# Encoder layer on one core: merge's router work tile by tile, TopK rounds moved, last stage with norms two tiles ahead

## The diff under test

In merge the loop is gone, and all chunks are written out in one order. `tail(c-1)` is taken apart by token tile b and laid behind single up tiles: turn(b) behind up tiles 0 and 2, route(b) behind 1 and 3, peak(b) (maximum and Exp) behind 2 and 4, share(b) behind 3 and 5, late(b) behind 4 and 6. `out` goes by single token tiles, so each has its add and its norm together. For the last chunk these steps run one token tile after the other. Of the sample rounds ten stand in merge's last chunk: one behind the last low half, four more ahead of `out`'s adds, three behind the first norm, two behind the second. Ten rounds are left for the experts' stage.

In the last stage the loop is gone too, the step is a single tile: gate(t, 0), turn(t+1), gate(t, 1), norm(t+2), close(t). x has three buffers; `l_xn` lies in memory of the gathered rows (`spare`), and ACT's Square of the norm writes to it instead of to `l_sig`.

```diff
-        def walk(split, up, tail, out, late, loop):
+        def walk(split, up, out, turn, route, peak, share, late, rounds):
+            def tail(c, ft):
+                if ft in (0, 2):
+                    turn(c, ft // 2)
+                if ft in (1, 3):
+                    route(c, ft // 2)
+                if ft in (2, 4):
+                    peak(c, ft // 2 - 1)
+                if ft in (3, 5):
+                    share(c, (ft - 3) // 2)
+                if ft in (4, 6):
+                    late(c, ft // 2 - 2)
             split(0)
-            up(0)
-            split(1)
-            out(0)
-            with loop(1, LAST) as c:
-                up(c)
-                tail(c - 1)
-                split(c + 1)
-                out(c)
-                late(c - 1)
...
+            for c in range(CHUNKS):
+                for ft in range(FT):
+                    up(c, ft)
+                    if c:
+                        tail(c - 1, ft)
+                    rounds(c, "up", ft)
+                if c < LAST:
+                    split(c + 1)
+                rounds(c, "between", 0)
+                for b in range(2):
+                    out(c, b)
+                    rounds(c, "out", b)
+            for b in range(2):
+                turn(LAST, b)
+                route(LAST, b)
+                peak(LAST, b)
+                share(LAST, b)
+                late(LAST, b)
+        ROUNDS = {(LAST, "up", 7): 1, (LAST, "between", 0): 4, (LAST, "out", 0): 3, (LAST, "out", 1): 2}
...
+            def rounds(c, where, n):
+                count = ROUNDS.get((c, where, n), 0)
+                if count:
                     for b in range(2):
                         dve.wait_ge(S2["aff_out"][b], LAST)
+                    top.some(dve, count)
...
-def stage_ple(core, w_gate, ahead):
+def stage_ple(core, w_gate, ahead, spare):
+    XB = 3
-        x = sb("l_x", [P, 2, D])
-        xn = sb("l_xn", [P, 2, D])
+        x = sb("l_x", [P, XB, D])
+        xn = spare[:, :, :].rearrange("p k c -> p (k c)").rearrange("p (b d) -> p b d", b=2)
...
-            with loop(0, H - 1) as i:
-                for b in range(2):
-                    gate(i, b, 0)
-                    turn(i + b, 1 - b)
-                    gate(i, b, 1)
-                    close(i, b)
-                    norm(i + 1, b)
...
+            for t in range(NT):
+                gate(t, 0)
+                if t + 1 < NT:
+                    turn(t + 1)
+                gate(t, 1)
+                if t + 2 < NT:
+                    norm(t + 2)
+                close(t)
...
+            def load(t):
+                if t >= XB:
+                    sp.wait_ge(S2["res"][(t - XB) % 2], (t - XB) // 2 + 1)
+                sp.dma_start(x[:, t % XB, :], core.x_res[rows(t), :]).then_inc(x_in[t % XB], 16)
...
+            for t in range(NT):
+                if t + XB < NT:
+                    load(t + XB)
+                store(t)
...
+            def norm(t):
+                b, i = t % 2, t // 2
+                act.wait_ge(x_in[t % XB], 16 * (t // XB) + 16)
+                if i:
+                    act.wait_ge(S2["tr"][b], i)
+                act.activation(xn[:, b, :], x[:, t % XB, :], ACT.Square, accum_out=st[:, b, 0:1]).then_inc(S2["sq"][b], 1)
```

More of the change, by code:

```diff
@@ new lines, in turn, with route @@
+            def turn(c, b):
+                pe.wait_ge(S["const"], 32)
+                pe.wait_ge(S2["xn"][b], c + 1)
+                for k in range(KT):
+                    last = pe.transpose(ps[:, 2 + 2 * b + k // 4, (k % 4) * P:(k % 4 + 1) * P], xn[:, b, k * P:(k + 1) * P],
+                                        core.ident[:, :])
+                last.then_inc(S2["tr"][b], 1)
+            def route(c, b):
+                pe.wait_ge(S2["xt"][b], c + 1)
+                pe.wait_ge(S2["aff_out"][b], c)
+                for k in range(KT):
+                    last = pe.matmul(ps[:, 6 + b, 0:E], xt[:, k * P:(k + 1) * P], w_r[:, k, :], start=(k == 0), stop=(k == KT - 1))
+                last.then_inc(S2["rt_mm"][b], 1)
@@ L1651, in _, with late @@
+            def late(c, b):
+                pe.wait_ge(S2["aff"][b], c + 1)
+                pe.transpose(ps[0:E, 6 + b, P:2 * P], lg[:, b, 1, :], core.ident[:, :]).then_inc(S2["aff_tr"][b], 1)
+            walk(skip, up, out, turn, route, skip, skip, late, skip)
         @block.scalar
@@ L1702, in late @@
[L1702 to L1707 removed]
+                b, use = ft % 2, c * (FT // 2) + ft // 2
+                if ft + 1 < FT:
+                    gate(c, ft + 1)
+                act.wait_ge(S2["sum"][b], use + 1)
+                if ft == 0:
+                    act.wait_ge(S2["out"][1], c)
@@ L1709, in _, with late @@
+            def late(c, b):
+                act.wait_ge(S2["aff_tr"][b], c + 1)
+                act.activation(aff[:, ds(c * CW + b * P, P)], ps[0:E, 6 + b, P:2 * P], ACT.Copy).then_inc(S2["aff_out"][b], 1)
+            walk(split, up, out, turn, skip, peak, skip, late, skip)
         @block.vector
@@ L2352, in close @@
                 act.activation(st[:, b, 6:7], st[:, b, 5:6], ACT.Sqrt).then_inc(S2["rt2"][b], 1)
-            def product(tiles):
-                for t in tiles:
-                    ahead.keep(act, t, PRODUCT_BANKS)
-            walk(norm, turn, product, gate, close, act.Fori)
+            walk(norm, turn, product, skip, close)
         @block.vector
```

349 lines of the change are left out of this document (141 added, 208 removed).

## What the kernel has to compute

```python
merged = sigmoid(gate_a) * (attn @ w_attn_up) + sigmoid(gate_l) * (gla @ w_gla_up)
x = x + merged @ w_out
tok = rms_norm(x, g_moe)
aff = softmax(tok @ w_router)            # 16 experts
gate, idx = top_k(aff.T, C)              # C = tokens / 8, per group of tokens
x = x + scatter_add(expert_swiglu(tok[idx]) * gate)
x = x + sigmoid(rms_norm(x, g_ple) @ w_ple_gate) * (p @ w_ple_proj)
y = rms_norm(x, g_final)
```

## Where the time went without the edit

| | |
|---|---|
| median of 3 runs | 2477.1 us (2476.11 to 2477.12) |
| the profiled execution | 2476.66 us |
| its span, first to last instruction | 2475.1 us, 34081 instructions |
| mean granted clock of TensorE | 0.944 of 2.4 GHz |
| busy: PE, DVE, ACT, POOL | 2202.5, 901.7, 654.7, 179.8 us |
| merge, last stage | about 976 to 1308.6 us, 2258 to 2475.1 us |

### Its profile

How to read it: one execution, slowest core, us unless ns; L and a number is a source line. 1 busy time by engine, 2 the same in 40 slices (tenths; PEclk the granted TensorE clock), 3 DMA queues, 4 the chain that set the end, 5 groups by cost and what they waited for, 6 DMA issues and landing times. The chain is left out here.

```text
span 2475.1 us, 34081 instructions
## 1 busy us (share of the span) xinstructions
PE 2202.5 (89%) x14162; PEld 1941.4 (78%) x14162; DVE 901.7 (36%) x1643; ACT 654.7 (26%) x1187; POOL 179.8 (7%) x258
## 2 busy tenths in 40 slices
PE   5995978999999997799973999999999999999776
PEld 5995864555788776788862999999999999996554
DVE  4203654444385785533376111111111111113344
ACT  4210224554333433333311111111111111114333
POOL 0111110000000000010000000000011000000000
PEclk9998988999999998999885999999999999999888
DMA  3212311111313314533216677777777677671111
GB/s 137 97 65 86 107 57 28 22 22 22 122 56 103 99 64 137 171 122 124 102 43 238 223 238 265 243 249 265 257 243 255 234 252 262 227 245 50 51 51 51
DMA packets 195815, 352.05 MB, mean 142 GB/s; under 512 B 21440, under 2 KB 72768, under 8 KB 194272
## 3 DMA queue, kind: packets, MB, share of 16 engines
q1 hardware_dynamic: 177296, 286.24, 33.9%
q0 software_dynamic: 18384, 63.84, 8.0%
HBM read 295.57 MB, written 54.44 MB: 141 GB/s over the span
## 5 line engine op out<-in xcount | busy, mean ns | idle before, releaser
L2068 PE MATMUL ps<-e_x,e_raw 128*128 128x160 f32 x4096 | 560.4, 300 | 0.0
L2068 PEld LDWEIGHTS ps<-e_x,e_raw 128*128 128x128 f32 x4096 | 558.0, 191 | 0.5
L2068 PE MATMUL ps<-e_h,e_raw 128*128 128x160 f32 x2048 | 296.8, 300 | 0.0
L2068 PEld LDWEIGHTS ps<-e_h,e_raw 128*128 128x128 f32 x2048 | 281.6, 191 | 0.9
L2173 ACT ACTIVATE aff_hidden<-ps 128x160 f32<-128x160 f32 x128 | 38.8, 303 | 495.0 <-PE ps L2068 495.0
L158 PE MATMUL ps<-act_hi,w_hi 128*128 128x512 f32 (+1 forms) x384 | 144.6, 376 | 6.3 <-DVE w_lo L308 4.3
L2193 DVE TENSOR_TENSOR aff_hidden<-ps,aff_hidden 128x160 f32<-128x160 f32 x128 | 41.6, 325 | 285.2 <-ACT aff_hidden L2173 285.2
L868 PE MATMUL ps<-a_p,v_ones 128*128 128x512 f32 (+1 forms) x288 | 140.2, 569 | 0.0
L159 PE MATMUL ps<-act_lo,w_hi 128*128 128x512 f32 (+1 forms) x384 | 138.8, 361 | 0.0
L160 PE MATMUL ps<-act_hi,w_lo 128*128 128x512 f32 (+1 forms) x384 | 138.4, 360 | 0.0
L2201 DVE TENSOR_SCALAR e_y_s<-ps,gate_s 128x256 f32<-128x256 f32 x64 | 30.9, 483 | 272.5 <-PE ps L2118 272.5
(11 more groups left out here) (282 smaller groups left out, 3754.9 us busy)
## 6 DMA issues: line engine op xcount, KB each, us to landing
e_raw<-in_w_gate_e SPq DMA_DIRECT2D x32, 2048.0 KB, 7.9
e_raw<-in_w_up_e SPq DMA_DIRECT2D x32, 2048.0 KB, 12.2
e_raw<-in_w_down_e SPq DMA_DIRECT2D x32, 2048.0 KB, 8.5
w_raw<-in_w_blk SPq DMA_DIRECT2D x10, 1024.0 KB, 5.0
w_raw<-fm_scratch SPq DMA_DIRECT2D x80, 128.0 KB, 3.8
w_raw<-in_w_blk SPq DMA_DIRECT2D x16, 512.0 KB, 4.9
fm_scratch<-gate_out POOLq DMA_DIRECT2D x32, 256.0 KB, 2.3
tm_scratch<-m_x POOLq DMA_DIRECT2D x50, 128.0 KB, 2.0
```

The costliest lines, as they stand in the source:

```text
L2068: last = pe.matmul(ps[:, bank, 0:CAP], raw[slot][:, k, cols], src[:, k, :], start=(k == 0), stop=(k == KT - 1))
```

## Measured

The kernel now needs 3.2% less time.

The changed kernel takes 2397.81 us (median of four runs, 2396.54 to 2399.4) against 2477.11 for the kernel before (four runs): a ratio of 0.968, interval 0.9664 to 0.9697. The forecast was 2396.4 with a range of 2388 to 2410. The profiled execution took 2399.4 us with a span of 2397.7, 77.4 us less than the span before.

What follows compares the result with a forecast made beforehand. The last stage was held bound by PE's waits for `l_xn`, merge by PE's order, the rounds after it by DVE. Gains of 67.7 + 10.65 - 1.4 + 3.75 = 80.7 us took 2477.1 to 2396.4 us, range 2388 to 2410.

Steps and rivals of the forecast that it cites:

- The term of 67.7 us: Last stage, first to last sigmoid: norm ahead of close makes tiles PE-bound at 11.80 us, 173.0 becoming 105.3 us.
- The ring of DVE and ACT: Last stage, new order: the chain of DVE and ACT work per tile, put at 11.2 us, under PE's 11.80.
- The first rival: Last stage paced by DVE and ACT, 12.5 us a tile with one more table load: 2402.7 us, chance 0.15.
- (a): Merge, ahead of each `out`: PE waits 2.35 us for the low half of the last `up` tile.
- (b): Merge, ahead of each chunk's first route: PE waits 1.1 us for the product and ACT's copy.
- the step at 54.35: Merge chunks 1 to 3: PE work of 50.9 us plus two waits, against 58.0 before; gain 10.65 us in all.
- The second rival: Merge's router slots still cost the clock, about 3.4 us in each of four chunks: 2410.0 us, chance 0.08.
- Last chunk: Merge's last chunk: 16.8 us less up to `out`, 18.2 more from there to the stage's end; loss 1.4 us.
- Tenth round: Ten TopK rounds instead of nine before merge's end, leaving less exposed behind it: gain 3.75 us.
- Rivals 3, 4 and 5: Last stage unchanged, 2464.1 (0.02); merge's table loads on the path, 2411.8 (0.05); fetching straight code, 2482 and more (0.01).

Runs made afterwards that it cites:

- The fillers: Matmuls of no use added to the changed kernel's merge: nine ahead of the low-half wait, four ahead of each first route, 2392.86 us; the nine alone, 2398.04 us.
- the second set of runs: The changed kernel run once more, unchanged, as base for the runs beside it: 2399.12 us, ratio 0.9686.

## Review

### Why the prediction was right, and where it was not

**Last stage, right.** The term of 67.7 us measured 67.8: tiles of 11.77 us against 11.80, nine of them 105.2 us against 105.3. The ring of DVE and ACT was put at 11.2 us, 0.6 under PE; the trace has 0.45 to 0.53 us of slack on both. The first rival (12.5 us a tile) did not come in, and the run with the norm put back shows the order to be the cause.

**Merge steps, mechanism right, one term missed.** Waits (a) and (b) were put at 2.35 and 1.1 us and measured 2.15 and 1.02; the step at 54.35, and it is 54.0 where the clock holds. The step that failed is the one that let wait (a) and the first route go without a price in clock. The second rival had the place at wait (b) and not the one at wait (a), and its price of 3.4 us per chunk was that of a longer fall. The trace has up to two falls a chunk of 1.5 to 1.6 us each, five in the three steps: 162.0 + 5 x 1.55 = 169.8, which is what was measured. The gain was 3.9 us instead of 10.65 in this execution, 6.9 in the next one of the same kernel and 10.0 in the one with the merge alone. The fillers show the place at wait (a) as a cause, and make the one behind the first route likely.

**Last chunk, right to about 1 us.** To `out` 32.1 us against 32.6, from there 58.6 against 59.1; as forecast the second tile goes through alone for 10 us at the end (1290.9 to 1300.9). That this order left 6.5 us to be had stood in the working, and wasn't drawn as a conclusion.

**Tenth round, right in the sum, no gain by itself.** The wait for `t_posf` fell by 3.7 us as forecast. But the same round is also in the 59.1 us of the last chunk, with the opposite sign. The sum is right, and the round nets to nothing, as the runs with nine and eleven show; it should not have been written down as a gain of 3.75 us. What the sum left out is the gather behind it: it took 1.7 us longer, since it now meets the weight loads. The prediction named nobody behind `t_posf`; POOL's gather is what stands there.

**Rivals 3, 4 and 5** did not come. ACT's busy time per step rose from 19.0 to 22.6 us, three table loads more, with PE at 54.0 us a step when the clock held. The Trainium skill's page "ScalarE: Activation LUTs", section "Table sets: the hidden batching unit", asks to batch activation calls by set. The trace does not bear that out as a cost on this path: ACT has over 30 us of idle time in a step. The straight code brought 9 more instruction packets (about eight were estimated), and neither in the three steps nor in the last stage does PE's list of waits show a stop for them:

```profile
q8 instruction: 113, 1.85, 0.3%
```

**The rest** is the 4.2 us upstream. Of the three differences (6.8 lost in the steps, 1.7 in the gather, 4.2 found), the last is no merit of the change. That the first trace's total lies within 3.3 us of the forecast is in part luck with the clock. The median, 1.4 us above the forecast, holds in the second set of runs too (2399.12), where steps and upstream share the loss differently.

### What to carry to other kernels

When a stage waits for itself, put the preparation of the next tile ahead of the closing of this one, and check the ring of the other engines against PE's time per tile: here half a microsecond of slack was enough, and 173 us became 105. An order that fills PE's low places with small work it owes anyway can be worth more than the sum of the waits: here a stretch at half clock stood behind many of the short waits, and none was left in the steps where the small work filled them. A step moved from behind a barrier to ahead of it on the same engine gained nothing by itself here; look at what it hides, and at which transfers its successors will then meet.

### What the runs showed of the hardware

In merge's steps the stretches at a granted clock of 0.50 lasted 3.4 us and cost 1.5 to 1.6 us each, with PE fully busy in them; in the last stage, with waits of 5.8 us, they lasted 6.8 us. They came about at the end of a wait of 2.15 us (20 of 28 chunks) and behind a wait of 1.02 us followed by 1.96 us of 16-column matmuls (7 of 28), so not every time: the same place in two executions of one kernel had one or not. Where PE had 2.2 us of matmuls in the longer wait none came at that place in eight chunks.

An indirect DMA of POOL that was issued while straight loads filled the DMA engines (387 GB/s) took 7.1 us to land, against 4.2 us when they were nearly idle (share 0.13).
